# Two reorderings in the mixer stage of a transformer kernel: one eviction on VectorE, four reads of PSUM on ScalarE

## The edit

In the VectorE program the call sequence `scale_by(5)`, `evict(21)`, `consume(4)`, `exponents(7)` becomes `level(4)`, which is `scale_by(5)`, `consume(4)`, `exponents(7)`, and then `evict(21)`. In the ScalarE program the exponentials of a round (`soften(u)`) come ahead of the branch for round 5, so the squares and copies of the recurrence's output stand behind `soften(5)` instead of ahead of it. No instruction is added or removed.

```diff
@@ mixer_dve
         rope(self.tile2(T_Q, 2), v["qr"][:, 0:2 * LAT], 4, self.ROT_Q)
         rope(self.tile2(T_Q + 2, 2), v["qr"][:, 2 * LAT:4 * LAT], 5, self.ROT_Q + 1)
-        scale_by(5)
+        level(4)
         evict(21)
-        consume(4)
-        exponents(7)
         dve.wait_ge(s["sigmoids"], self.GATES_SIG)
@@ mixer_act
         for u in range(8):
+            soften(u)
             if u == 5:
                 act.wait_ge(s["hg_mm"], self.HG_OUT)
                 for i in range(2):
@@
                     act.copy(v["o_hg"][:, 512 * i:512 * i + 512], bank[6 + i][:, :]).then_inc(s["hg_taken"], 1)
-            soften(u)
             if u == 7:
```

## What the kernel has to compute

```python
def second_block(x, ...):
    h = rmsnorm(x, attn_norm[layer])
    proj = h @ w_in[layer]
    nsa_q, nsa_kv, nsa_gate, hg_q, hg_f, hg_i, hg_g, merge_logits = jnp.split(proj, ...)
    o_nsa = nsa_mixer(...)                       # softmax over compressed, selected, window keys
    o_hg = hgrn2_mixer(hg_q, hg_f, hg_i, lb)     # S_t = f_t S_(t-1) + k_t v_t ; o_t = q_t S_t
    o_hg = rmsnorm(o_hg, hg_norm[layer]) * jax.nn.silu(hg_g)
    mixed = sigmoid(gate_nsa) * (o_nsa @ w_br_nsa) + sigmoid(gate_hg) * (o_hg @ w_br_hg)
    x = x + mixed @ w_out[layer]
    x = x + hier_moe(rmsnorm(x, ffn_norm[layer]), ...)
```

## Where the time went without the edit

| quantity | value |
|---|---|
| time, median of 3 runs | 2035.5 us (2033.05 to 2041.56) |
| time of the profiled execution | 2033.05 us |
| its span in the profile | 2031.3 us |
| busy: PE / DVE / ACT | 1838.1 us (90%) / 712.1 us (35%) / 322.8 us (16%) |
| chain that ended last: PE / DMA / DVE | 78% / 19% / 2% |
| of that, waiting for the experts' weights (`ring<-w_moe`) | 16% |
| granted clock from 1430 to 1459 us, 1459 to 1465, 1465 to 1505 | 1.00, 0.72, 1.00 |

### One profiled run, no edit

One profiled execution on the slowest core, in us unless ns is written; L12 is line 12 of the kernel. 1 busy time (PEld: TensorE's weight loads), 2 busy tenths in 40 slices (PEclk: granted clock), 3 DMA queues, 4 the chain that ended last, 5 costly groups with the idle time before them and its releaser, 6 DMA issues.

```text
span 2031.3 us, 31735 instructions
## 1 busy us (share of the span) xinstructions
PE 1838.1 (90%) x13804; PEld 1243.8 (61%) x13804; DVE 712.1 (35%) x1587; ACT 322.8 (16%) x727; POOL 0.2 (0%) x4
## 2 busy tenths in 40 slices
PE   7999999999999999999999999999999866667765
PEld 3456644444444444777778888868888645555554
DVE  1355534333334113444444422367443211111112
ACT  0233213100110001222121101211231100000001
POOL 0000000000000000000000000000000000000000
PEclk9999999999999999999999999999999988988889
DMA  9355671221122120111333544231317999999996
GB/s 404 125 208 233 264 230 42 83 81 49 77 83 114 57 83 37 63 63 63 125 116 136 196 179 165 80 125 63 122 65 323 426 428 428 428 428 428 428 427 286
DMA packets 28694, 394.01 MB, mean 194 GB/s; under 512 B 3264, under 2 KB 5312, under 8 KB 5696
## 3 DMA queue, kind: packets, MB, share of 16 engines
q1 hardware_dynamic: 28000, 388.49, 47.1%
q10 hardware_dynamic: 608, 4.25, 1.0%
HBM read 391.68 MB, written 1.05 MB: 193 GB/s over the span
## 4 chain that ended last, share of the span: by engine, by line
PE 78%; DMA 19%; DVE 2%; issue 1%; ACT 1%; SPq 0%; DVEq 0%
PE bank L413 37%; DMA ring<-w_moe 16%; PE bank L466 15%; PE bank L1316 3%; PE bank L2512 3%; PE bank L685 2%; PE bank L1200 2%; PE bank L609 2%; PE bank L1312 1%; DMA arena<-w_moe 1%; PE bank L989 1%; DMA arena<-w_mla_in 1%; PE bank L1633 1%; PE bank L965 1%; PE bank L1350 1%; PE bank L1368 1%
## 5 line engine op out<-in xcount | busy, mean ns | idle before, releaser
L413 PE MATMUL bank<-layer_input,ring 128*128 128x256 f32 (+1 forms) x1792 | 532.3, 459 | 6.0 <-DVE arena L1223 5.0
L413 PEld LDWEIGHTS bank<-layer_input,ring 128*128 128x128 f32 x1792 | 341.7, 192 | 190.8 <-issue 152.6
L466 PE MATMUL bank<-arena,ring 128*128 128x256 f32 (+1 forms) x804 | 250.7, 473 | 0.8 <-DVE arena L1451 0.6
L466 PEld LDWEIGHTS bank<-arena,ring 128*128 128x128 f32 x804 | 152.3, 190 | 97.2 <-issue 85.0
L1219 DVE TENSOR_SCALAR arena<-bank,vectors 128x512 f32<-128x512 f32 (+1 forms) x88 | 55.5, 672 | 267.0 <-PE bank L413 241.7
L2512 PE MATMUL bank<-ring,arena 128*32 128x128 f32 x1920 | 77.6, 329 | 56.9 <-DMA ring<-w_moe 56.1
L2512 PEld LDWEIGHTS bank<-ring,arena 128*32 128x32 f32 x1920 | 66.7, 133 | 69.2 <-DMA ring<-w_moe 66.5
L525 DVE SCALAR_TENSOR_TENSOR residual<-bank,ada,residual 128x256 f32<-128x256 f32 x48 | 21.8, 481 | 244.1 <-PE bank L466 244.0
L1223 DVE SCALAR_TENSOR_TENSOR arena<-bank,vectors,arena 128x510 f32<-128x510 f32 (+1 forms) x176 | 100.2, 611 | 12.2 <-DVE arena L1219 6.1
L2512 PE MATMUL bank<-arena 128*32 128x128 f32 x2080 | 72.8, 299 | 31.7 <-DMA arena<-w_moe 31.7
L413 PE MATMUL bank<-arena 128*128 128x128 f32 (+3 forms) x464 | 95.8, 356 | 1.9 <-DVE arena L2497 1.0
(11 more groups left out here) (393 smaller groups left out, 1975.4 us busy)
## 6 DMA issues: line engine op xcount, KB each, us to landing
arena<-w_moe SPq DMA_DIRECT2D x48, 2048.0 KB, 26.5
ring<-w_moe SPq DMA_DIRECT2D x45, 2048.0 KB, 25.8
ring<-w_ffn_in SPq DMA_DIRECT2D x22, 2048.0 KB, 7.7
ring<-w_ada_late SPq DMA_DIRECT2D x16, 2560.0 KB, 10.5
ring<-w_ffn_out SPq DMA_DIRECT2D x8, 2816.0 KB, 10.0
ring<-w_proj SPq DMA_DIRECT2D x7, 3072.0 KB, 10.3
ring<-w_na_pair SPq DMA_DIRECT2D x8, 1536.0 KB, 6.2
ring<-w_ada SPq DMA_DIRECT2D x2, 2048.0 KB, 10.6
```

The costliest lines, as they stand in the source:

```text
L413: last = pe.matmul(out, a, b, start=(k == 0), stop=(k == len(lhs) - 1))
L466: last = eng.matmul(bank[oc % 2][:, 0:w], self.ring[g % 2][:, o:o + P], rhs(k), start=(k == 0), stop=(k == nk - 1))
```

## Expected

TensorE was taken to bound the stretch from the first score matmuls to the end of the attention rounds; 3.9 + 3.1 = 7.0 us of delay on 2035.5 gave 2042.5 us, range 2037 to 2049.

## Timing with the edit

Run time went up by 0.76%.

The changed kernel takes 2053.12 us (median of 5 runs, 2049.93 to 2057.23) where the kernel before took 2035.78 us in the runs beside it. The ratio on record is 1.0076, with a 95% interval of 1.0055 to 1.0095, or 15.5 us; it is not the quotient of these two medians, which lie 17.3 us apart. All 27 runs of the changed kernel on record have a median of 2050.96 us. The profiled execution spans 2049.0 us where the one before spanned 2031.3.

A forecast was written before the change was run, and what follows sets the result against it.

The forecast's parts named there:

- Which waits arise: Mixer: TensorE waits longer for the 22nd eviction and for round 5's squares and copies; the two terms total 7.0 us.
- The first wait's size: Before the first score matmuls: VectorE work put ahead of the 22nd eviction moves TensorE's chain back 3.9 us.
- The second wait's size: Row sums in round 5: squares and copies behind the sixth round's exponentials make them start 3.1 us later.
- The delay reaches the end: Behind the mixer: TensorE runs without a wait to the expert stage, so the 7.0 us reach the end nearly one to one.

The follow-up runs named there:

- the second edit alone: Against the kernel before, only ScalarE's sixth-round exponentials moved ahead of the recurrence's squares and copies, VectorE's order kept: ratio 1.0022 (1.0000 to 1.0044).
- a second comparison: The kernel with both edits, unchanged, measured again against the kernel before, on the chip of the first-wait-filled kernel: ratio 1.0089 (1.0061 to 1.0117).
- the first alone: Against the kernel before, only VectorE's level 4 products and next exponents moved ahead of the 22nd eviction, ScalarE's order kept: ratio 1.0020 (0.9995 to 1.0044).

## Afterwards

### Why the prediction was wrong

The main cause of the 15.5 us is two new waits of TensorE together with the lower clock around and behind them. In the profile the mixer took 16.1 us longer: 6.8 us of net delay up to the two places where TensorE waits, and 9.3 us of slower work behind them.

- **Which waits arise: right.** The prediction said that TensorE would wait longer for the later eviction of the 22nd projection group and, in round 5 of the attention, for ScalarE's squares and copies, and it counted no other delay in the mixer. The trace after has these two waits, 4.75 us (0.83 before) and 4.47 us (none before).
- **The first wait's size: right.** 3.9 us of VectorE work ahead of the eviction were forecast; the first score matmuls came 3.9 us later.
- **The second wait's size: nearly right, in part by luck.** 3.1 us more were forecast until the row sums of the recurrence's squares; 2.8 were measured. The sum assumed that the slower stretch which the kernel before has just ahead of the row sums would stay. It went with the first edit, so TensorE arrived 1.6 us sooner and waited longer, 4.47 us, to about the same end. With the second edit alone the stretch stayed, and the wait was 3.0 us.
```profile
1330.90 1.37 PE L1672 MATMUL bank<-arena 64*32 64x64 f32 x73 [4.67 <-issue]
```

```profile
1326.90:1328.90 2.00, 0.00 (x0) 0.00 (x0) 1.97 (x3) 0.00 (x0) 0.00 (x0) 1.00 1.00 426
1328.90:1330.90 2.00, 0.00 (x1) 0.00 (x0) 0.01 (x1) 1.06 (x1) 0.00 (x0) 0.62 0.90 381
1330.90:1332.90 2.00, 2.00 (x76) 1.84 (x76) 0.49 (x2) 0.00 (x0) 0.00 (x0) 0.50 0.97 418
1332.90:1334.90 2.00, 2.00 (x8) 1.50 (x8) 0.53 (x1) 0.00 (x0) 0.00 (x0) 0.50 0.06 21
```

The clock fell during the idle time and stayed at 0.50 behind it. All eight profiles of this study show the same at this place, ahead of the change, behind idle times of 4.57 to 5.99 us.

- **That the wait's emptiness does it is shown for the first wait.** With both edits and nine unused matmuls in each of the two waits, the scores started just as late, VectorE and the transfers did the same, and the clock stayed at 1.00: the 4.3 us went to 0.0 and the 1.7 us behind the second wait to 0.1. Empty, the first wait cost 4.3 to 4.4 us behind it in four profiles of four; filled, 0.0 and 1.7 us in two. So filling is not a full guarantee. Behind the second wait of 4.47 us the cost was 1.6 to 1.7 us in three profiles with the wait empty and 0.1 us in two with it filled. The times agree: against the kernel before, the ratio went from 1.0076 (1.0089 in a second comparison) to 1.0045 (1.0022 to 1.0068) with both waits filled, though the intervals overlap; and with the first wait alone filled the kernel took 2045.79 us on the chip where both edits without filling took 2055.51.
- **The two edits do more together than alone.** Alone they added 6.5 us (the eviction) and 3.1 us (ScalarE's reads) in the profile, 9.6 in sum, and ratios of 1.0020 and 1.0022; together 16.1. With the first alone the old slow stretch of 1.6 us went; with the second alone the wait of 3.0 us was followed by full speed. Together the second wait is followed by three slower stretches, 5.0 us.
- **What stays open.** The slower group of round 6 came only with both waits empty, in two profiles of two, and went when either was filled. That of round 7 came in four of the five profiles that have both edits, filled or not, and in none of the kernels with one edit. With TensorE busy throughout, the kernel before has such a group too (0.70 from 1459.3 to 1464.6 us). So these 3.3 us are not put down to one wait, and what starts a lower stretch in busy work was not found.
- **The delay reaches the end: right.** The experts' first load moved from 1535.11 to 1551.72 us, the span from 2031.3 to 2049.0.

On the gate itself, the Trainium skill, page "TensorE: Matmul & The Clock Gate", Part 1, says that "the default state is throttled, and activity releases the throttle". The trace agrees in part: the clock was 1.00 while TensorE was busy ahead of the first wait and 0.55 late in its idle time, but 0.50 held through 8.5 us of nearly full work behind it, and the kernel before had 0.70 with TensorE busy throughout. The Trainium skill, same page, section "HAM oscillation — how this bites in real kernels", describes waits after which the next work starts at the lower clock. The trace agrees for the empty wait of 4.75 us; around the end of that of 4.47 us, within 0.4 us of it, the clock fell in each of the three profiles that have this wait empty; behind the wait of 3.01 us it was 1.00.

### What to carry to other kernels

Where TensorE is the engine without waits, a reordering that makes it wait costs the wait and can cost as much again in slower work behind it: here 3.9 us of added wait brought 4.3 us more, while a wait of 3.0 us brought 0.1. Put evictions that release TensorE ahead of work that nobody waits for yet, and before summing look in the trace for an idle time of like length and at the granted clock behind it. If the wait can't be removed, harmless matmuls in it can hold the clock, as the filled waits show, though not in every case.

### What the runs showed that was not expected

The lower clock outlasted the wait: 8.5 us at 0.50 with TensorE 8.47 us busy, for an idle time of 4.75 us. And work ahead of the change is not at the same place in every profile: in four of the eight profiles a group of rotation matmuls just ahead of the change starts at 1380.3 to 1380.8 us, in the other four at 1388.6 to 1389.5, though the kernels differ only behind it. Two single profiles can thus differ by 9 us for no reason of the change, so differences were taken from a common instruction.
